# Fewer separations between TensorE's matmuls in a two-block transformer kernel: pairs, interleaving and slot release without drains

**Profiler page.** How to read it: one execution, slowest core, us unless ns; L and a number is a source line. 1 busy time by engine, 2 the same in 40 slices (tenths; PEclk the granted TensorE clock), 3 DMA queues, 4 the chain that set the end, 5 groups by cost and what they waited for, 6 DMA issues and landing times.

```text
span 1622.2 us, 22777 instructions
## 1 busy us (share of the span) xinstructions
PE 1553.5 (96%) x9097; PEld 1202.2 (74%) x9097; DVE 883.5 (54%) x1567; ACT 631.8 (39%) x1140; POOL 610.5 (38%) x452
## 2 busy tenths in 40 slices
PE   7999999999999899999999989999999999999997
PEld 6887666887887667787767766666787787778776
DVE  4894555137972566437259984478476422332224
ACT  5323656254322456444234225654444222212222
POOL 5464112344544211444425342212254344444441
PEclk9999999999999999999999999999999999999999
DMA  9474001143632101242303221101232232332321
GB/s 346 162 279 156 27 27 54 64 162 111 234 99 85 54 28 51 69 130 96 104 27 104 80 83 53 53 27 53 62 134 78 91 104 81 102 101 81 104 79 77
DMA packets 86217, 158.69 MB, mean 98 GB/s; under 512 B 2736, under 2 KB 20704, under 8 KB 86112
## 3 DMA queue, kind: packets, MB, share of 16 engines
q1 hardware_dynamic: 82256, 148.91, 27.5%
q10 hardware_dynamic: 3856, 8.32, 1.5%
HBM read 155.10 MB, written 2.12 MB: 97 GB/s over the span
## 4 chain that ended last, share of the span: by engine, by line
PE 78%; DVE 13%; issue 3%; ACT 2%; DMA 1%; POOL 1%; PEld 1%; SPq 0%; DVEq 0%; ACTq 0%; PEldq 0%
PE banks L404 10%; PE banks L406 10%; PE banks L405 10%; PE banks L400 8%; PE banks L402 8%; PE banks L401 8%; PE banks L522 4%; PE banks L524 3%; PE banks L523 3%; PE banks L547 2%; PE banks L572 2%; PE banks L562 2%; DVE slots L1904 2%; DVE max L1902 2%; DVE slots L1808 1%
## 5 line engine op out<-in xcount | busy, mean ns | idle before, releaser
L378 POOL TENSOR_TENSOR w_lo<-w_raw,w_hi 128x512 fp32r<-128x512 f32 x440 | 597.0, 1390 | 975.1 <-ACT w_hi L975 975.1
L975 ACT ACTIVATE w_hi<-w_raw 128x2048 fp32r<-128x2048 f32 (+1 forms) x112 | 210.9, 1883 | 213.3 <-DMA w_raw<-w_ff_dram 154.0
L400 PE MATMUL banks<-xh,w_hi 128*128 128x512 f32 x640 | 251.8, 394 | 5.5 <-issue 4.3
L402 PE MATMUL banks<-xh,w_lo 128*128 128x512 f32 x640 | 249.3, 390 | 0.0
L401 PE MATMUL banks<-xl,w_hi 128*128 128x512 f32 x640 | 249.2, 389 | 0.0
L404 PE MATMUL banks<-w_hi,xh 128*128 128x512 f32 x384 | 153.3, 399 | 12.1 <-POOL w_lo L374 9.4
L404 PE MATMUL banks<-w_hi,yh 128*128 128x512 f32 x384 | 152.8, 398 | 8.8 <-issue 3.9
L406 PE MATMUL banks<-w_hi,yl 128*128 128x512 f32 x384 | 151.0, 393 | 0.0
L405 PE MATMUL banks<-w_lo,yh 128*128 128x512 f32 x384 | 150.8, 393 | 0.0
L406 PE MATMUL banks<-w_hi,xl 128*128 128x512 f32 x384 | 150.3, 391 | 0.0
L405 PE MATMUL banks<-w_lo,xh 128*128 128x512 f32 x384 | 150.2, 391 | 0.0
(11 more groups left out here) (335 smaller groups left out, 2508.9 us busy)
## 6 DMA issues: line engine op xcount, KB each, us to landing
w_raw<-w_ff_dram SPq DMA_DIRECT2D x32, 1024.0 KB, 5.2
w_raw<-w_in_dram SPq DMA_DIRECT2D x22, 1024.0 KB, 5.1
work_hi<-w_ada_dram SPq DMA_DIRECT2D x16, 1024.0 KB, 7.1
w_raw<-rec_w_in_dram SPq DMA_DIRECT2D x16, 1024.0 KB, 5.3
w_raw<-att_w_in_dram SPq DMA_DIRECT2D x14, 1024.0 KB, 6.7
work_lo<-w_ada_dram SPq DMA_DIRECT2D x8, 1024.0 KB, 7.6
w_raw<-ple_w_gate_dram SPq DMA_DIRECT2D x8, 1024.0 KB, 5.2
w_raw<-att_w_out_dram SPq DMA_DIRECT2D x4, 1024.0 KB, 5.1
```

Of the source, the lines that this page charges most:

```text
L378: ins = pool.tensor_tensor(wlo[s][:, k, :], raw[s][:, k, :], wh[s][:, k, :].bitcast(F32), ALU.subtract)
L400: pe.matmul(out, w_h, x_h, start=start, stop=False)
L402: return pe.matmul(out, w_l, x_h, start=False, stop=stop)
L975: act.activation(wh[s][:, 0:kn, :], raw[s][:, 0:kn, :], ACT.Copy).then_inc(w_split, 1)
```

**Timings so far.**

| what | before |
| --- | --- |
| time, median of 3 runs | 1622.12 us (1621.27 to 1622.21) |
| profiled execution: time, span | 1623.98 us, 1622.2 us |
| granted TensorE clock, mean | 0.993 |
| busy share: PE, PEld, DVE, ACT, POOL | 96%, 74%, 54%, 39%, 38% |
| chain that ended last: PE, DVE, issue, ACT | 78%, 13%, 3%, 2% |
| DMA queues, share of 16 engines | 27.5% + 1.5% and less |

**Computes.**

```python
def fox_mixer(u, w_in, b_f, w_out):          # layer 0
    q, k, v, g, fl = jnp.split(u @ w_in, ...)
    c = jnp.cumsum(log_sigmoid(fl + b_f), axis=1)
    attn = fox_attention(heads(q), heads(k), heads(v), c)     # softmax(q k / 8 + c_q - c_k), causal
    return (attn * silu(g)) @ w_out

def hgrn2_mixer(u, w_in, lb, out_gain, w_out):   # layer 1
    q, fl, inp, g = jnp.split(u @ w_in, ...)
    log_f = logaddexp(log(lb), log1p(-lb) + log_sigmoid(fl)); k = -expm1(log_f)
    # state = exp(sum log_f) * state + k^T v ; o = q state, per head
    o = o * rsqrt(mean(o * o) + EPS) * out_gain
    return (o * silu(g)) @ w_out

def second_block(x, c, ...):
    ...
    isc = sum_h relu(q_i k_i) * w_i; sel = top_k(isc, 128)     # per query
    oa = softmax attention over sel                            # 8 heads of 64
    ob = stick-breaking attention                              # 8 heads of 64
    merged = sigmoid(gate_a) * (oa @ w_up_a) + sigmoid(gate_b) * (ob @ w_up_b)
    x = x + ga1 * rmsnorm(merged @ w_out, g_post_mix)
    h = rmsnorm(x, g_pre_ffn) * (1 + sc2) + sh2
    x = x + ga2 * rmsnorm(relu(h @ w_ff1) ** 2 @ w_ff2, g_post_ffn)
```

**Patch.**

1. The semaphore that frees a chunk's slot is looked up per chunk (`released`): a chunk that ends a group is free when the group's last bank, or the gate tile, counts full; chunks in mid-group count on `w_free` as before. All the drains that stood behind groups and gate tiles are gone; one drain is added in `fq1`.
2. In the recurrence the gate units stand behind the two heads' bursts of a level together, one or two units at a time (`REC_UNITS`), instead of one behind each burst. VectorE's `decay` and `keep` count their semaphore from the instruction itself, without waiting for their own end first.
3. In both attentions the last gate tile's units are spread over the last steps and two steps more (`LAST_SPREAD`); TensorE's waits at the end of the attention move into or behind the next stage's first matmuls.
4. The third strip's choice ends with the selection of the maxima; its comparisons (`compare`, `keep_ties`) run on VectorE in steps 1 and 3 of the top attention, and the triangle copy in step 4. The scratch of the choice lies elsewhere in slot A.

```diff
--- before.py
+++ after.py
@@ -33,7 +33,9 @@
 GATE_B = [3, 7, 0, 4, 1, 5, 2, 6]
 TREE = {4: 0, 8: 128, 16: 192, 32: 224, 64: 240, 128: 248}
 KOFF = [0, 128, 384, 768]
+REC_UNITS = [(0, 1), (2, 3), (4, 5), (6, 7), (8,), (9, 10), (11, 12), (13,)]
 SPREAD = {4: [(), (0, 1, 2), (3, 4, 5), (6, 7)], 2: [(0, 1, 2), (3, 4, 5, 6, 7)]}
+LAST_SPREAD = {4: [(), (0, 1), (2,), (3,), (4, 5), (6, 7)], 2: [(0,), (1, 2), (3, 4), (5, 6, 7)]}
 F32 = mybir.dt.float32
 F32R = mybir.dt.float32r
 I32 = mybir.dt.int32
@@ -261,6 +263,75 @@
 
             return 2 if c in [BASE[f"mid{l}"][1] + n for l in range(2) for n in range(2)] else 4
 
+        released, counted = {}, [0]
+
+        def by_count(c):
+            counted[0] += 1
+            released[c] = (w_free, counted[0])
+
+        def by_bank(c, n):
+            released[c] = (bank_full, n + 1)
+
+        def by_group(c, n):
+            by_count(c)
+            by_bank(c + 1, n + 3)
+
...
+        by_group(BASE["tv0"][1], BASE["tv0"][0])
+        for name, count in (("v0", 1), ("q0", 2), ("ka0", 1), ("kb0", 1)):
+            by_groups(name, count)
+        by_tiles("g0")
...
+        n, c = BASE["ffn"][0], BASE["ffn"][1]
+        for i in range(1, 9):
+            if i < 8:
+                by_group(c, n)
+                n, c = n + 4, c + 2
+            for g in range(2):
+                by_bank(c + g, n + 4 * g + 3)
+            n, c = n + 8, c + 2
+        assert sorted(released) == list(range(CHUNKS)), CHUNKS
+
         ctx.enter_context(nc.allow_non_contiguous_dma(reason="small columns of gains"))
         block = ctx.enter_context(nc.Block())
 
@@ -275,7 +346,7 @@
 
                 c = count[0]
                 if c >= SLOTS:
-                    sp.wait_ge(w_free, c - SLOTS + 1)
+                    sp.wait_ge(*released[c - SLOTS])
                 count[0] += 1
                 return c % SLOTS
 
@@ -423,8 +494,6 @@
                                        feature_major, ch == 0 and k == 0, ch == chunks - 1 and k == kn - 1)
                         if ch == chunks - 1:
                             mm.then_inc(bank_full, 1)
-                            if m == 3:
-                                pe.drain().then_inc(w_free, 1)
                         elif m == 3:
                             mm.then_inc(w_free, 1)
                         if between:
@@ -449,8 +518,8 @@
                                            ch == 0 and k == 0, ch == 1 and k == 3)
                             if ch == 1:
                                 mm.then_inc(bank_full, 1)
-                        if half == 1:
-                            pe.drain().then_inc(w_free, 1)
+                            elif half == 1 and m == 3:
+                                mm.then_inc(w_free, 1)
 
             def groups(name, count, kinds, skip=0, **kw):
 
...
@@ -524,8 +592,6 @@
                 mm = pe.matmul(ps[:, 7, :], w_l, xh[:, k, :], start=False, stop=k == 7)
                 if k == 7:
                     mm.then_inc(sg(x + "_full"), 1)
-                    if tile % 2:
-                        pe.drain().then_inc(w_free, 1)
 
             def all_banks_free(name):
 
@@ -572,11 +638,9 @@
                                 mm = pe.matmul(ps[HD * e:HD * e + HD, 6, q * P:q * P + P], v_of(j, 2 * i + e),
                                                turned[e][b % 2][:, j * P:j * P + P], start=j == 0, stop=j == q)
                         mm.then_inc(sg(x + "_summed"), 1)
-                    if t < steps:
-                        for k in SPREAD[per][t % per]:
-                            beside(side, t // per, k)
-                pe.wait_ge(sg(x + "_out"), pairs)
-                pe.wait_ge(sg(side + "_free"), KT + 1)
+                    last = t - (steps - per)
+                    for k in SPREAD[per][t % per] if last < 0 else LAST_SPREAD[per][last] if last < per + 2 else ():
+                        beside(side, min(t // per, KT - 1), k)
 
             n0 = BASE["tv0"][0]
             for k in range(KT):
...
@@ -643,7 +706,10 @@
 
 
                 groups(f"outa{l}", 1, False, act_h=yh, act_l=yl, ready=(sg("rec_split" if l else "fox_split"), 0),
+                       tile_ready=None if l else lambda m: (sg("fox_out"), 8 if m == 3 else 7),
                        between=last_pair_turned if l else None)
+                if l == 0:
+                    pe.wait_ge(sg("g0_free"), KT + 1)
                 n = BASE[f"pt{l}"][0]
                 pe.wait_ge(sg("p_in"), 16 * (l + 1))
                 for k in range(2):
@@ -703,7 +769,7 @@
                     mm.then_inc(sg("last_sums"), 1)
 
             groups("fq1", 1, True, skip=3, between=last_sums)
-            pe.sem_inc(bank_full, 1)
+            pe.drain().then_inc(bank_full, 1)
             all_banks_free("outa1")
             pe.sem_inc(sg("rec_full"), 2)
             pe.wait_ge(sg("f_ready"), KT)
@@ -725,9 +791,8 @@
                                 mm = pe.matmul(ps[b:b + w, e, j * w:j * w + w], k_[e][:, ks:ks + w], q_[e][:, qs:qs + w],
                                                start=True, stop=True)
                         mm.then_inc(sg("lev_used"), 1)
-                        u = 2 * s + e
-                        for unit in [u] if u < 8 else [] if u == 8 else [u - 1] if u < 15 else []:
-                            beside("g1", 2 * i + unit // 8, unit % 8)
+                    for unit in REC_UNITS[s]:
+                        beside("g1", 2 * i + unit // 8, unit % 8)
                     if i > 0 and s in (4, 6):
                         if s == 6 or i > 1:
                             pe.wait_ge(sg("o_gated"), 2 * (i - 1) + (s == 6))
...
@@ -890,6 +953,8 @@
             pe.wait_ge(sg("tri_ready"), 1)
             for u in (2, 1, 0):
                 stick_first(0, u)
+            pe.wait_ge(sg("top_out"), 4)
+            pe.wait_ge(sg("ga2_free"), KT + 1)
             for i in range(4):
                 stick_beside(i, 0)
                 stick_sums(i, 3)
@@ -941,8 +1006,6 @@
             for m in range(4):
                 half_of(1, m, 0)
                 half_of(1, m, 1).then_inc(bank_full, 1)
-            for ch in range(2):
-                pe.drain().then_inc(w_free, 1)
 
             n, c, _, _ = BASE["ffn"]
             u0 = BASE["norm3"][2]
@@ -1134,7 +1197,7 @@
             def attention(x, pairs, side, probs, turned, emptied):
                 steps, per = 4 * pairs, pairs // 2
                 for t in range(steps + 2):
-                    if t % per == 0 and 0 < t <= steps:
+                    if t % per == 0 and 0 < t < steps:
                         emptied(t // per - 1)
                     if t % per == 1 and t // per % 2 == 0 and t > 1:
                         high_after(side, t // per // 2 - 1)
@@ -1152,6 +1215,8 @@
                             if b >= 2:
                                 act.wait_ge(sg(x + "_summed"), b - 1)
                             act.activation(turned[e][b % 2][:, 0:kw], ps[:, 4 + e, 0:kw], ACT.Copy).then_inc(sg(x + "_evac"), 1)
+                emptied(KT - 1)
+                act.wait_ge(sg(side + "_free"), KT + 1)
 
             def gate_of_fox(tile):
 
@@ -1601,10 +1666,12 @@
                 lows(name, n + TV_T[2], 2)
                 lows(name, n + TV_T[3], 3)
 
-            def attention(x, pairs, strip, probs, output):
+            def attention(x, pairs, strip, probs, output, beside=None):
 
                 steps = 4 * pairs
                 for t in range(steps + 4):
+                    if beside:
+                        beside(t)
                     if t >= 7 and t % 4 == 3:
                         output(t // 4 - 1)
                     if t < steps:
...
@@ -1796,8 +1863,7 @@
 
                     dve.wait_ge(sg("lev_used"), 16 * i + (2 * s + e - 1))
                     if s == 1:
-                        V.after(dve.tensor_tensor(q_[e], q_[e], feat["B"][:, 2 * i + e, :], ALU.mult))
-                        dve.sem_inc(sg("lev_qk"), 1)
+                        dve.tensor_tensor(q_[e], q_[e], feat["B"][:, 2 * i + e, :], ALU.mult).then_inc(sg("lev_qk"), 1)
                         return
                     half = 1 << (s - 2)
                     f = (feat["B"][:, 2 * i + e, :] if half == 1 else r_f2[:, 2 * i + e, :] if half == 2 else
@@ -1805,18 +1871,16 @@
                     n = T // (2 * half)
                     x = bass.AP(slots[:, :].tensor, (2 * i + e) * T + half, [[4 * 4096, P], [2 * 4096 - half, 2], [2 * half, n], [1, half]])
                     f = bass.AP(f.tensor, f.offset, [f.ap[0], [1, 2], [2, n], [0, half]])
-                    V.after(dve.tensor_tensor(x, x, f, ALU.mult))
-                    dve.sem_inc(sg("lev_qk" if s < 8 else "kd_ready"), 1)
+                    dve.tensor_tensor(x, x, f, ALU.mult).then_inc(sg("lev_qk" if s < 8 else "kd_ready"), 1)
 
                 def keep(e, s):
 
                     dve.wait_ge(sg("lev_used"), 16 * i + (2 * s + e + 1))
                     if s == 0 and i > 0:
```

(86 more changed lines are left out.)

**Estimate beforehand.** TensorE was taken to set the pace in all stages touched, so the time between its matmuls could be won: 21 + 6 + 5 + 3 = 35 us, of which 34 were taken, giving 1588 us, range 1577 to 1602 us.

**Effect.** The changed kernel takes 1573.98 us, the median of 4 runs (1571.42 to 1575.84), against 1621.94 us before (four runs, one more than in the table of the kernel before). The profiled execution spans 1569.6 us instead of 1622.2.

A forecast was written before the change was run, and what follows sets the result against it.

The forecast's parts named there:

- the drains: Behind group ends and gate tiles: 43 group ends at 0.43 us are 18.5, smaller ones add about 3; 21 us saved.
- the recurrence: Recurrence stage: fewer switches between bursts and dense matmuls, and VectorE no longer waiting for itself, save net 6 us.
- the breaks: Recurrence, between bursts and dense matmuls: pairing removes about 28 switches at 0.2 us each, 6 us.
- the self-waits: Recurrence, VectorE: dropping them may take half of TensorE's 4.9 us of waits at L725.
- the start of the top attention: No 3.6 us wait for the third strip, about 2 us of clock regained, less VectorE's delay inside: 5 us.
- the tails of the attentions: Ends of both attentions: filled by the last gate tile's units, they give 3 us.
- All four terms: Savings summed over group ends and gate tiles 21, recurrence 6, top attention's start 5, attention ends 3: 35 us.
- The way to 1626 us: Strongest opposite case: 28 pairs each make TensorE wait 0.9 us more for VectorE, 25 us, and weights come too late.

**Why the forecast had the direction and the order of causes right, and the size too small.**

**The main cause: TensorE's drains cost by themselves.** The kernel gained 48.0 us (1621.94 to 1573.98), and the drains are about half of it. With all the drains put back, and the weight slots still freed by the new signals, it took 1598.52 us, so the drains alone account for 23.5 us. This and the gains below are differences of ratios to the kernel before, which was timed again beside each run; the plain differences of the times are up to 1 us larger or smaller. The forecast said 21, as 43 group ends at 0.43 us and some smaller ones. The mechanism held. A drain's true price is a little higher: in the kernel before, a group's first matmul starts 0.65 us behind the last one, and the second 0.30 us later, instead of 0.227 us twice, so 0.50 us. The forecast spread the 10.6 us that a 310 us window loses over 22 group ends and counted with 0.43 us each, but 10.6 / 22 is 0.48, and the window shows 21 such gaps, which gives the 0.50; the start times beside one drain would have given the price directly.

That the drains freed the slots late, and the weights therefore came late, is not the cause of these 23.5 us: the slots were free early in that run. In the kernel before, TensorE's waits for low parts of weights, the first of all apart, were 1.8 us, and 2.4 after. Late signals without drains were not run.

The Trainium skill's page "TensorE: Matmul & The Clock Gate", section "Step-by-step: what each phase is for", says that one matmul's emptying of the array overlaps the next one's filling, which is why a stream of them costs only its columns. The trace agrees for the stream: 0.2264 us for each of 1369 matmuls of 512 columns once nothing stood between them. The 0.50 us at a drain is measured; what it is made of, lost overlap or other time, no run here shows.

**The step that failed: the recurrence was mis-sized.** The forecast was 6 us net there: 5.6 for 28 breaks between bursts and dense matmuls, 2.5 at most for VectorE's dropped self-waits, less something for the second head's shorter time. With both undone the kernel took 1584.52 us, 10.5 us more, and the stage was 11.1 us longer. With the self-waits alone put back it took 1582.09 us, 7.1 us more (9.05 in the stage); with one unit behind each burst alone 1577.31 us, 3.6 us more (4.7 in the stage). So the breaks were forecast nearly right, by a count that was too high (24 went, 56 to 32, and not 28), and the self-waits were worth nearly three times the 2.5 us that the forecast gave them at most. The forecast read their worth from TensorE's idle time, 4.9 us of waits for VectorE. That showed how little TensorE waited while its own order was slow, not what VectorE would hold back once TensorE was faster. The rows to read, in the kernel before, were VectorE's own (start us, us, line):

```profile
564.63 0.69 DVE L1808 TENSOR_TENSOR slots<-slots 128x512 f32<-128x512 f32 x1
565.47 0.30 DVE L1816 COPY_PREDICATED work_lo<-ev,banks 128x128 f32<-128x128 int32 x1
565.92 0.69 DVE L1808 TENSOR_TENSOR slots<-slots 128x512 f32<-128x512 f32 x1
```

next to TensorE's bursts, each followed by its unit:

```profile
565.98 0.46 PE L725 MATMUL banks<-slots 128*32 128x32 f32 x32
...
567.27 0.46 PE L725 MATMUL banks<-slots 128*32 128x32 f32 x32
```

Decay and keep repeated every 1.29 us (0.69 + 0.15 + 0.30 + 0.15), a burst and its unit every 1.28 to 1.29 us. Both engines stood at the same pace, so that TensorE's shortened part ran into VectorE where the self-waits stayed: the pairs then shortened the stage by 2.05 us (114.73 to 112.68) instead of 4.7. With the self-waits gone VectorE needs 0.81 us for one head, and TensorE takes 2.28 us for two. That either part would be worth little by itself was a theory of the experiments, and it fell: undone alone they cost 3.6 and 7.1 us, together 10.5.

The Trainium skill's page "VectorE: DVE Perf Modes", section "The DRAIN you can't avoid", reports a chain of copies that took the same time with a semaphore after each as with one at the end, and concludes that the semaphore costs nothing extra. Here VectorE counts a semaphore at each instruction in both kernels, and what differs is the wait for it, so the sentence does not carry over, and the measurement decides: where VectorE waits for its own semaphore between two instructions on different data, the next one starts 0.84 us behind the decay instead of 0.60 or 0.61 us.

**Near its size: the start of the top attention.** Forecast 5 us, of a wait of 3.6 us and a lower clock behind it. With the third strip's comparisons put ahead of the attention again the kernel took 1579.10 us, 5.7 us more: TensorE waited 5.3 us in one piece, and the granted clock over the 19 us behind that was 0.83 on average instead of 1.00, so that a part of it ran at 1.2 GHz and not 2.4. Other kernels with the comparisons moved have no such wait and yet 0.91 there, so that the clock is not always regained. The delay that the moved comparisons cause inside the attention is one wait of 1.9 us.

**Near its size, but within the noise: the tails of the attentions.** Forecast 3 us; with the last gate tile and the end waits as before the kernel took 1577.08 us, 3.2 us more, with an interval that overlaps with the changed kernel's. The stretch behind the first attention alone was 1.7 us longer.

**The range was too narrow upwards.** All four terms came out above their forecast, so the errors added instead of cancelling; the drains and the self-waits had both been priced below what the rows gave. Of the 14.0 us that the forecast fell short, 4.5 are the recurrence, 2.5 the drains, 0.9 the other two terms, 1 was taken off the sum without a reason, and 5.1 stay open. The way to 1626 us, each pair making TensorE wait 0.9 us more, did not come about: TensorE's waits for VectorE in the recurrence are 3.9 us in all, where they were 4.9. What the 5.1 us beyond the four parts belong to, the medians can't tell: their intervals are of that size.

**What to carry to other kernels.**

Where TensorE streams, take a drain's price from two start-to-start times beside it, multiply by the drains that nothing else hides, and let the last matmul's own semaphore free the buffer instead. When an instruction stream is tuned against another engine, compare the two paces of one loop step, not the idle time of the slower one: at 1.28 against 1.29 us a small idle time hides that each engine limits the other. Signal from the instruction itself where its own engine does not need the result next.

**What the runs showed of the hardware.**

VectorE's decay reads two tensors in SBUF. It took 0.69 us as a rule, and more than twice that while GpSimd split a weight chunk, in the changed kernel from 521.57 us on:

```profile
521.57 6.36 POOL L449 TENSOR_TENSOR w_lo<-w_raw,w_hi 128x512 fp32r<-128x512 f32 x4 [12.45 <-ACT w_hi L1038]
```

```profile
523.53 1.56 DVE L1874 TENSOR_TENSOR slots<-slots 128x512 f32<-128x512 f32 x1
525.01 0.29 DVE L1881 COPY_PREDICATED work_lo<-ev,banks 128x128 f32<-128x128 int32 x1
525.21 1.57 DVE L1874 TENSOR_TENSOR slots<-slots 128x512 f32<-128x512 f32 x1
...
526.91 1.57 DVE L1874 TENSOR_TENSOR slots<-slots,work_hi 128x512 f32<-128x512 f32 x1
...
528.59 0.68 DVE L1874 TENSOR_TENSOR slots<-slots,work_hi 128x512 f32<-128x512 f32 x1
```

GpSimd ends at 527.93 us, and the next decay takes 0.68 us. Within that stretch VectorE's step from decay to decay is 1.69 us, as it was before with the self-waits (decays at 534.39, 536.09 and 537.78 us): there the dropped waits win nothing, and the pairs leave TensorE waiting 0.84 and 0.93 us in one piece. Of the 3.9 us that TensorE still waits for VectorE in the recurrence, 3.7 end in such a stretch. No run moved GpSimd's work away, so that its part is read from the coincidence in time. The Trainium skill's page "SBUF — State Buffer", section "SBUF: two separate sides", says that a VectorE instruction with two SBUF inputs and a GpSimd instruction that reads SBUF exclude each other for a whole instruction. The rows agree in the count: VectorE got one decay through for each of GpSimd's four. They agree less in the size: GpSimd's took 1.59 us each here and 1.26 in the last stage (5.04 us for four), and 0.69 and 1.26 us one after the other would be 1.95 us, where a step took 1.69.
